# A two-layer encoder step: the second layer's norm and turn of x run inside the first layer's output stage

## What was changed

The first block is built for layer one alone. `tail(ahead)` puts the second layer's steps into the output stage of the first layer: loading x back from memory (`next_x`), the square and reciprocal root (`nsq`), the multiply (`nmul`) and the turn with its copies (`nt`). They stand between the steps of tiles 7 and 8; tiles 6, 7 and 8 are taken from where they already lie. `mi8`, and the two buffers of `mi`, serve as work space. The first weights (`next_w`) are asked for once TensorE is through with the last gate product. The other tables, the second weights and the band that the first block had loaded are now asked for at the start of the second layer's second block, ahead of the index weights, and the scaling of the gains stands there as well. TensorE waits there for the first weights. The last layer's output stage keeps its order.

```diff
-def tail():
+def tail(ahead):
...
+    if ahead:
+        def put(key, *new):
+            main[main.index(key):main.index(key)] = new
+
+        put(("out0", 8, 0), ("next_g",), ("next_x", 0), ("next_x", 1))
+        put(("gate3", 7, 1), ("nsq", 0), ("nmul", 0), ("nsq", 1), ("nmul", 1))
+        put(("turn_x", 8), ("nt", 0), ("next_x", 2))
+        put(("ple", 8, 0), ("nt", 1), ("next_x", 3), ("nsq", 2), ("nmul", 2))
+        put(("gate0", 8, 0), ("nt", 2), ("next_x", 4), ("nsq", 3), ("nmul", 3))
+        put(("gate3", 8, 0), ("nt", 3), ("next_x", 5), ("nsq", 6), ("nmul", 6))
+        put(("ple", 8, 1), ("nsq", 4), ("nmul", 4), ("nt", 6))
+        put(("gate0", 8, 1), ("nt", 4), ("nsq", 7), ("nmul", 7))
+        put(("gate3", 8, 1), ("nt", 7), ("nsq", 5), ("nmul", 5))
+        put(("store", 8), ("nt", 5), ("nsq", 8), ("nmul", 8))
+        main += [("next_w",), ("nt", 8)]
...
+        def load_tables(sp, l):
+            sp.dma_start(gains[:, :, :], lay(ins["g_qk"], l).unsqueeze(0)
+                         .to_broadcast([P, 8, HD])).then_inc(vec_loaded, 16)
+            load_chunk(sp, l, 1, w_second)
+            sp.dma_start(band, lay(ins["bias_p"], l)).then_inc(band_loaded, 16)
+            for dst, src in ((g_ple_c, "g_ple"), (g_cq_c, "g_cq")):
+                sp.dma_start(dst[:, :], lay(ins[src], l)).then_inc(vec_loaded, 16)
+            sp.dma_start(g_ckv[:, :], ins["g_ckv"][bass.ds(l, 1), :].to_broadcast([P, CKV])).then_inc(vec_loaded, 16)
+            sp.dma_start(g_rope[:, :, :], lay(ins["g_rope"], l).unsqueeze(0)
+                         .to_broadcast([P, 2, RR])).then_inc(vec_loaded, 16)
+            sp.dma_start(b_f[:, :], ins["b_f"][bass.ds(l, 1), :].to_broadcast([P, H])).then_inc(vec_loaded, 16)
+
...
+            ahead = layer + 1 < DEPTH
+            ending = tail(ahead)
+            ordinal3, pj_use3, t_use3, o_use3 = count_uses(ending)
+
+            if layer == 0:
...
+                    if layer:
+                        load_tables(sp, layer)
                     load_chunk(sp, layer, INDEX_CHUNK, rest_loaded)
...
+                        if (g, t, i) == (A, 0, 0) and layer:
+                            pe.wait_ge(w_first, 2 * 16)
...
+                    if layer:
+                        dve.wait_ge(vec_loaded, 6 * 16)
+                        for i in (0, 2, 4):
+                            dve.tensor_scalar(gains[:, i, :], gains[:, i, :], HD ** -0.5, None,
+                                              ALU.mult).then_inc(gains_scaled, 1)
+                            own(gains_scaled)
...
+                def next_in(t):
+
+                    return mi[:, t % 2, :] if t < 6 else xi(t)
+
+                def next_out(t):
+                    return xn3[:, :] if t == 8 else next_in(t)
...
+                        elif st == "next_g":
+                            sp.dma_start(g_in_c[:, :], lay(ins["g_in"], layer + 1)).then_inc(next_gain, 16)
+                        elif st == "next_x":
+                            (t,) = a
+                            if t < 2:
+                                sp.wait_ge(t_full, t_use3["turn_m", 6 + t, 1])
+                            else:
+                                sp.wait_ge(next_turned, 2 * ordinal3["nt", t - 2])
+                            sp.dma_start(next_in(t), layer_x(layer + 1, t)).then_inc(next_loaded[t % 2], 16)
+                        elif st == "next_w":
+                            sp.wait_ge(b_full, 2 * NT)
+                            load_chunk(sp, layer + 1, 0, w_first)
...
+                        if st == "nt":
+                            (t,) = a
+                            n = ordinal3["nt", t]
+                            pe.wait_ge(next_normed, n)
+                            pe.wait_ge(t_free, t_use3["turn_x", 8 if n > 1 else 7, 1])
+                            for j in range(2):
+                                if n > 1:
+                                    pe.wait_ge(next_half1 if j else next_half0, n - 1)
+                                for k in range(4):
+                                    c = 4 * j + k
+                                    m = nc.tensor.transpose(tb[:, j, k * P:(k + 1) * P],
+                                                            next_out(t)[:, c * P:(c + 1) * P], ident[:, :])
+                                m.then_inc(next_turned, 1)
...
+                            if ahead and t == 8:
+                                pe.wait_ge(next_half0, 1)
+                                pe.wait_ge(next_half1, 1)
...
+                        if st == "nsq":
+                            (t,) = a
+                            n = ordinal3["nsq", t]
+                            if t < 6:
+                                act.wait_ge(next_loaded[t % 2], 16 * (t // 2 + 1))
+                            else:
+                                act.wait_ge(x2_ready, 2 * t + 2)
+                            if n == 1:
+                                act.wait_ge(t_full, t_use3["turn_m", 8, 1])
+                            else:
+                                act.wait_ge(next_squared, n - 1)
+                            act.activation(mi8[:, :], next_in(t), ACT.Square, scale=DM ** -0.5,
+                                           accum_out=st_next[:, t:t + 1]).then_inc(next_squared, 1)
+                            own(next_squared)
+                        elif st == "nt":
+                            (t,) = a
+                            n = ordinal3["nt", t]
+                            act.wait_ge(next_gain, 16)
+                            act.wait_ge(next_turned, 2 * n - 1)
+                            for k in range(4):
+                                x = copy(xn_t[:, k, t * P:(t + 1) * P], tb[:, 0, k * P:(k + 1) * P],
+                                         scale=g_in_c[:, k:k + 1])
+                            x.then_inc(next_half0, 1)
+                            own(next_half0)
...
+                        elif st == "nsq":
+                            (t,) = a
+                            pool.wait_ge(next_squared, ordinal3["nsq", t])
+                            link(pool.tensor_scalar(st_next[:, NT + t:NT + t + 1], st_next[:, t:t + 1], EPS, None, ALU.add))
+                            pool.tensor_tensor(st_next[:, NT + t:NT + t + 1], st_next[:, NT + t:NT + t + 1],
+                                               half[:, 0:1], ALU.pow).then_inc(next_rstd, 1)
+                            own(next_rstd)
...
+                        elif st == "nmul":
+                            (t,) = a
+                            dve.wait_ge(next_rstd, ordinal3["nsq", t])
+                            if t in (6, 7):
+                                dve.wait_ge(x2_stored, 16 * (t + 1))
+                            if t == 8:
+                                dve.wait_ge(t_full, t_use3["turn_x", 8, 1])
+                            dve.tensor_scalar(next_out(t), next_in(t), st_next[:, NT + t:NT + t + 1], None,
+                                              ALU.mult).then_inc(next_normed, 1)
+                            own(next_normed)
+                        elif st == "nt":
+                            (t,) = a
+                            n = ordinal3["nt", t]
+                            dve.wait_ge(next_gain, 16)
+                            dve.wait_ge(next_turned, 2 * n)
+                            for k in range(4, 8):
+                                x = dve.tensor_scalar(xn_t[:, k, t * P:(t + 1) * P], tb[:, 1, (k - 4) * P:(k - 3) * P],
+                                                      g_in_c[:, k:k + 1], None, ALU.mult)
+                            x.then_inc(next_half1, 1)
+                            own(next_half1)
```

More of the change, by code:

```diff
@@ L724, in build @@
         xn_ready = sem("xn_ready")
+        next_gain, next_loaded = sem("next_gain"), [sem(f"next_loaded{i}") for i in range(2)]
+        next_squared, next_rstd, next_normed = sem("next_squared"), sem("next_rstd"), sem("next_normed")
+        next_turned, next_half0, next_half1 = sem("next_turned"), sem("next_half0"), sem("next_half1")
         of_first = x_loaded + [x_squared, x_rstd, x_normed, gains_scaled, pool_step, vec_loaded, w_first, g_loaded,
@@ L733, in build @@
             iq_diag_ready, wsel_ready, own_ready, rows_summed, bias_loaded]
-        of_second = [w_second, band_loaded] + w_loaded + [
+        of_second = [w_second, band_loaded, w_first, vec_loaded, gains_scaled] + w_loaded + [
             s for s in all_sems if s not in (*of_first, *of_last, *weights_ahead, *w_loaded, s_load, s_id)] + [
@@ L737, in build @@
                                         probs_ready, pv_done, mixed)]
+        def load_tables(sp, l):
[9 more added lines that the diff above has]
+            sp.dma_start(b_f[:, :], ins["b_f"][bass.ds(l, 1), :].to_broadcast([P, H])).then_inc(vec_loaded, 16)
         order = schedule()
         ordinal, pj_use, t_use, o_use = count_uses(order)
-        ending = tail()
-        ordinal3, pj_use3, t_use3, o_use3 = count_uses(ending)
```

(135 more changed lines are left out.)

## What the kernel has to compute

```python
def trunk_layer(x, p, past, w):
    ...
    z = split_columns(rms_norm(x, w['g_in']) @ w['w_in'])
    ...
    x = x + mix @ w['w_out']
    x = x + jax.nn.sigmoid(rms_norm(x, w['g_ple']) @ w['w_ple_gate']) * (p @ w['w_ple_proj'])
    return x, (a_k, a_v, b_ckv, b_kr, c_k, c_v, c_ik, d_k, d_v, d_lf)
```

## Baseline

| what | value |
|---|---|
| time, median of 3 (lowest to highest) | 3038.35 us (3038.28 to 3040.16) |
| the profiled execution: its own time, its span | 3047.14 us, 3045.4 us |
| TensorE busy | 2591.4 us, 85% of the span |
| VectorE, ScalarE, GpSimd busy | 53%, 36%, 15% |
| mean granted clock of TensorE | 0.932 of full speed |
| HBM read, written | 113.81 MB, 28.23 MB |
| DMA queue, share of 16 engines | 14.3% |

### Its profile

One profiled execution on the slowest core, in us unless ns is written; L12 is line 12 of the kernel. 1 busy time (PEld: TensorE's weight loads), 2 busy tenths in 40 slices (PEclk: granted clock), 3 DMA queues, 4 the chain that ended last, 5 costly groups with the idle time before them and its releaser, 6 DMA issues. The chain is left out here.

```text
span 3045.4 us, 34968 instructions
## 1 busy us (share of the span) xinstructions
PE 2591.4 (85%) x11330; PEld 1483.4 (49%) x11330; DVE 1610.8 (53%) x3420; ACT 1092.0 (36%) x2781; POOL 460.0 (15%) x955
## 2 busy tenths in 40 slices
PE   6788788898889798999866887888888897989998
PEld 3344455565555544444333444555655665444443
DVE  2467586765666522352125675767656665223521
ACT  3334345544544422111133343445445444221111
POOL 1210222120011012110012101221200110121100
PEclk9899999999999998899978999989999998988999
DMA  5001000100011241112050010001000112411120
GB/s 174 3 8 43 26 6 9 62 12 15 15 46 46 80 147 53 44 60 87 21 167 3 11 40 26 8 8 62 11 15 16 46 45 78 142 59 44 60 87 21
DMA packets 106637, 145.22 MB, mean 48 GB/s; under 512 B 27608, under 2 KB 85848, under 8 KB 104152
## 3 DMA queue, kind: packets, MB, share of 16 engines
q1 hardware_dynamic: 106456, 142.99, 14.3%
HBM read 113.81 MB, written 28.23 MB: 47 GB/s over the span
## 5 line engine op out<-in xcount | busy, mean ns | idle before, releaser
L1062 PE MATMUL pj<-w_buf,xn_t 128*128 128x512 f32 (+5 forms) x2880 | 972.7, 491 | 35.9 <-ACT sq L1253 10.3
L1062 PEld LDWEIGHTS pj<-w_buf,xn_t 128*128 128x128 f32 x2880 | 546.0, 194 | 390.8 <-issue 267.5
L1435 DVE MAX8 top<-acc 128x8 f32<-128x512 f32 (+5 forms) x384 | 343.6, 895 | 13.2
L1438 DVE MATCH_REPLACE8 acc<-top,acc 128x512 f32<-128x512 f32 (+5 forms) x384 | 336.3, 876 | 0.0
L1833 PE MATMUL sc<-xn_t,mi_t 128*128 128x512 f32 x576 | 281.4, 636 | 3.5 <-DVE kt L2159 1.8
L1050 PE MATMUL tb<-ident,probs 128*128 128x128 f32 x1104 | 176.5, 285 | 121.9 <-ACT idxs L1384 40.3
L1833 PE MATMUL sc<-w_buf,xn_t 128*128 128x512 f32 x576 | 258.2, 594 | 0.0
L1396 ACT ACTIVATE probs<-probs,nmx 128x640 f32<-128x640 f32 (+7 forms) x256 | 193.3, 755 | 159.7 <-DVE nmx L1567 145.2
L1050 PEld LDWEIGHTS tb<-ident,probs 128*128 128x128 f32 x1104 | 126.7, 143 | 183.7 <-issue 106.0
L1221 ACT ACTIVATE z<-pj 128x512 f32<-128x512 f32 (+2 forms) x180 | 74.2, 412 | 382.2 <-issue 203.0
L1084 PE MATMUL sc<-kt,qt 64*128 64x512 f32 (+7 forms) x768 | 204.0, 544 | 7.8 <-ACT kt L1221 7.7
(11 more groups left out here) (271 smaller groups left out, 2890.6 us busy)
## 6 DMA issues: line engine op xcount, KB each, us to landing
w_buf<-in_w_in SPq DMA_DIRECT2D x18, 1024.0 KB, 9.0
mix_scratch<-mixt SPq DMA_DIRECT2D x64, 128.0 KB, 1.8
ct<-in_a_past SPq DMA_DIRECT2D x8, 1024.0 KB, 5.5
kt<-mix_scratch SPq DMA_DIRECT2D x16, 512.0 KB, 4.1
xn_t<-in_w_out SPq DMA_DIRECT2D x2, 4096.0 KB, 14.0
w_buf<-in_w_gate SPq DMA_DIRECT2D x4, 2048.0 KB, 10.8
ct<-in_d_past SPq DMA_DIRECT2D x8, 1024.0 KB, 4.8
out_xs<-xi_more SPq DMA_DIRECT2D x12, 512.0 KB, 2.9
```

The source lines that it names most:

```text
L1062: m = nc.tensor.matmul(pj[:, 0:n], xn_t[:, k, t * P:(t + 1) * P], w[:, k, col:col + n], start=k == 0, stop=k == KC - 1)
L1435: link(dve.max(top8[:, :], x))
L1438: link(dve.match_replace(x, top8[:, :], x, TAKEN))
```

## Expected

TensorE was taken to bound the end of layer one, leaving 57.9 us to shorten. Terms of 12 + 8 + 4 + 18 = 42 us save 16, less one for the clock: 3023 us, range 3014 to 3031.

## Timing with the edit

Change in run time: -0.20%.

| | before | after |
|---|---|---|
| time, median (lowest to highest) of 19 runs each | 3038.66 us (3034.40 to 3044.43) | 3032.65 us (3028.08 to 3037.40) |
| ratio after to before, 95% interval | | 0.9980 (0.9973 to 0.9986) |
| the profiled execution's own time, its span | 3047.14 us, 3045.4 us | 3029.91 us, 3028.1 us |
| TensorE busy, mean granted clock | 2591.4 us, 0.932 | 2578.9 us, 0.937 |
| HBM read | 113.81 MB | 112.24 MB |

The kernel is 6.0 us faster by the medians, and the interval of the ratio makes that 4 to 8 us. The two profiled spans differ by 17.3 us, but part of this lies before the place of the change: the turn that begins it starts at 1494.67 us before and at 1488.91 us after, and another 2.9 us of the difference lie behind it, in the rest of layer two.

A forecast was written before the change was run, and what follows sets the result against it.

The forecast's parts named there:

- TensorE does bound the end of the first layer: End of layer one: last gate matmuls run nearly back to back on TensorE until 1517.2.
- the last gate product ends about 12 us later: Output stage of layer one: added turns and stalls delay the last gate product by about 12 us.
- eight turns, 8 us: Before the last gate product: eight tiles turned at 1.04 us each at full clock, about 8 us.
- waits, net of those that were there before, of 4 to 5 us: Between the added turns: some 4 to 5 us of TensorE stalls, net of gaps filled.
- The step that failed: the loads: Start of layer two's projections: issuing tables about 8 us, index weights 10.6 us, first projections fitting under that; 18 us summed.
- The barrier and tile 8: After the last gate product: tile 8's chain and tile 5's turn about 8 us, barrier and clearing about 4 us.
- the norm's chain of about 3 us: Between added turns: start of a square to end of the norm's multiply takes 3.0 us, with 1.9 or 3.5 us of matmuls.
- The clock: one microsecond forecast: Whole change: one us taken off the 16 us gain for the clock, leaving 15 us.
- The terms of 12, 12 and 18 us: Later gate product 12; tile 8 with tile 5's turn 8 plus barrier 4; loads 18: 42 us in place of 57.9.
- The strongest way to a loss: Output stage: eight unhidden chains, about 5.5 us each, gates 44 us later, about 3054 us; slower by over 0.2%: chance 0.05.

## Looking back

### Why the prediction was wrong

The prediction said 15 us faster, 3014 to 3031 us in all, and the kernel took 3032.65 us, 6.0 us faster (4 to 8 by the interval). The direction was right; the gain was 40% of the forecast. The places named below are, in order of time: the last gate product of layer one, the first projection of layer two, its index projection (the first work that needs the index weights), and mark two, the first turn of queries and keys. Mark one is the first turn after tile 7's last gate product.

**Main cause.** The removed block freed 34.0 us between the last gate product and the first projection (47.3 us before, 13.3 us after). The turns put into the output stage took back 13.1 us, and the loads 12.3 us: 10.4 us ahead of the index projection and 1.9 us behind it, nearly all of the latter by a lower clock. That leaves 8.7 us in the traces and 6.0 us in the medians. The loss to the loads is one of order. Before, the second layer's tables, second weights and band landed while the nine tiles of x were normed and turned, and the index weights were alone in the queue. The change removed that cover and put the index weights behind everything else, and TensorE stood 11.8 us before the index projection. With nothing changed but the order of these requests, index weights and band first, the wait fell to 2.5 us, the stretch between the marks by 11.0 us (111.6 to 100.6), and the kernel took 3020.07 us, a ratio to before of 0.993 (0.991 to 0.995), some three times the gain.

**What was right.** TensorE does bound the end of the first layer: of the 22.6 us from mark one to the end of the last gate product it was idle for 3.9 us before. The forecast that the last gate product ends about 12 us later measured 13.1 us (35.7 us after). It came so close in part by luck, as its parts did not: it counted eight turns, 8 us, where seven stand before that end, 7.3 us at full clock; waits, net of those that were there before, of 4 to 5 us, where they were 3.3 us; and no loss of clock there, where it was 2.6 us.

**The step that failed: the loads.** The prediction gave 18 us from the first table's request to the index projection, 8 us for issuing the tables and 10.6 us for the index weights, as before. It measured 21.0 us, and the index projection ran 1.8 us slower as well. Issuing took 7.1 us, a little less than forecast, but from the request for the index weights to their use 14.0 us passed. The 10.6 us had been misread as the price of the load. They are the first projection, 9.3 us, and a wait of 1.3 us for ScalarE; the load itself had landed after 8.1 us, alone in the queue. Behind the others it landed after 13.9 us. The two requests for the index weights alone took 3.6 us to issue where they had taken 1.0, and 284 GB/s were moving during the wait. The Trainium skill, "DMA: Bandwidth & Descriptors", section "Queues, rings and completion order", says that each DMA engine consumes the descriptors of a ring in ring order. By that rule a load waits for what was asked for ahead of it, and the reordered kernels agree: the wait went from 11.8 us to under 3 us.

**The prediction saw only the load that TensorE waits for itself.** With the index weights and the two small matrices put ahead, but not the band (the table of the prompt rows' bias), the kernel took 3029.03 us: the wait returned one step later, 6.3 us at the turn behind the index projection, for GpSimd stood at the landing of the band, which it masks before it does anything for the index.

**The barrier and tile 8: 12 us forecast, 13.3 us measured.** Tile 8's square, norm, turn and copy, and tile 5's turn, were put at 8 us and ended 8.8 us after the last gate product; the barrier and the clearing were put at 4 us and took 4.4 us. The prediction did not see that the first weights, asked for only after the last gate product, set nearly the same time: with the norm left out, the first projection came just 0.8 us earlier, waiting for them. The norm still cost something, as tile 8's holds the barrier and with it the requests for the tables: with all of it left out these came 5.5 us sooner after mark one, and the index projection started 5.2 us sooner. Asking for the first weights still later, at the start of the second layer, left 2.6 of the 8.7 us in the trace and a ratio of 0.9991 (0.9979 to 1.0002), against 0.9980 with the early request. That points to the early request as carrying most of the gain; the two intervals overlap, so the times do not show it.

**The waits between the turns: another cause than forecast.** The prediction took them for the norm's chain of about 3 us. With every square, root and multiply left out, only 1.9 us of the 13.1 went away. The larger waits (2.8 and 2.1 us, around the turn of tile 8) are for the copies out of the two banks: one for VectorE, which comes to its copy only after two steps of the gate, one for ScalarE, whose eight copies take 2.3 us.

**The clock: one microsecond forecast, about four lost.** After those two waits the granted clock was 0.53, close to 1.2 of 2.4 GHz, for 5.4 us, and a turn and a product with p took 2.6 us longer than at full clock; after the 11.8 us wait it was 0.76 on average, and the index projection took 6.0 us instead of 4.2. The Trainium skill, "TensorE: Matmul & The Clock Gate", Part 1, states a half rate of 1.2 GHz and a full rate of 2.4 GHz, set by how busy the engine was; the 0.53 here, and the 1.00 that was granted up to the first of the two waits and again from 5.4 us after the second, agree. The first of the two losses is inside the 13.1 us above.

**The sum.** The terms of 12, 12 and 18 us came out as 13.1, 13.3 and 21.0 us, and 1.8 us of clock behind them: of 15.9 us, 8.7 are left, as the two traces show between the same two marks. Of the 7.2 us between them, the loads and the slow index projection behind them make 4.8. The medians show 6.0 us, and the cause of the last 2.7 us stays open. With 40.4 us of idle time added ahead of the loads the kernel became 35.6 us slower, some 5 us either way, and its trace shows about 8 us made up after mark two, where the granted clock was 0.96 for 400 us and 0.94 in the changed kernel. So a part of a gain here may be paid back in clock; but single traces of the same code also differ by 5 to 6 us outside the marks.

**The other side.** The strongest way to a loss, eight turns with their chains unhidden and 3054 us, did not come near: of the waits before the gate products' end, those for the next tile's multiply were 0.2 to 0.5 us each.

### What to carry to other kernels

When a stage is removed, list the loads that landed under it: they now stand in front of the next stage, in the order in which they were asked for. Put them in the order of first use, by every engine and not by TensorE alone; here the better order took 11.0 us off the stretch from which the removal had taken 8.7 us. And where a load's duration is taken from a trace, look at what was in its queue then, and at whether the work that uses it was waiting for it at all.

### What the runs showed of the hardware

- Waits of 2.8 and 2.1 us, with one turn of 1.06 us between them, were followed by a granted clock of about half (0.53) for 5.4 us; it was 1.00 up to the end of the first wait, and again in the 23 us behind.
- Issuing took longer with other loads pending: two requests of 592 KB each took 1.0 us when no others were pending and 3.6 us when some 3.6 MB had been asked for in the 7 us before.
- Twenty-four loads of 4 KB, each waited for, took 40 us in all, 1.7 us each.
- After 50.6 us of idle time ahead of the index projection, TensorE was granted 0.96 of its clock over 400 us behind mark two, and 0.94 in the six kernels that idled 16 us at most at a time there.
